# Scores ahead of the transposes in the attention loop of a hybrid decoder layer

### What does this kernel compute?

```python
h = rms_norm(x, norm_pre_g[layer])
proj = jnp.einsum('bsd,de->bse', h, w_in[layer])
q_a, k_a, v_a, g_a, f_a, q_b, k_b, v_b, g_b = jnp.split(proj, offsets, axis=-1)
log_f = jax.nn.log_sigmoid((f_a + fox_forget_b[layer]).astype(jnp.float32))
y_a = fox_attention(split_heads(q_a, 8), split_heads(k_a, 8), split_heads(v_a, 8), log_f.transpose(0, 2, 1))
y_a = merge_heads(y_a) * jax.nn.silu(g_a)
y_b = moba_attention(split_heads(q_b, 8), split_heads(k_b, 8), split_heads(v_b, 8), slopes)
y_b = merge_heads(y_b) * jax.nn.silu(g_b)
y = jnp.einsum('bse,ed->bsd', jnp.concatenate([y_a, y_b], axis=-1), w_out[layer])
x = x + rms_norm(y, norm_post_g[layer])
...
# fox: logits = q k^T * scale + F[t] - F[s], causal; moba: logits = q k^T * scale - slope * (t - s), causal
p = jax.nn.softmax(logits, axis=-1)
```

### What does the change do?

In `attend` TensorE issues the scores of pair i-1 directly behind the query, and the transposes of pair i-2 behind them. VectorE now waits for the scores (and the bias) ahead of the query's low part, and makes the low parts of the transposed probabilities behind the logits instead of ahead of them. The order of ScalarE and GpSimd is as it was, and so is TensorE's behind the last round; there VectorE waits for the scores behind both low parts instead of between them.

```diff
--- before.py
+++ after.py
@@ -611,11 +611,9 @@
                 dve.wait_ge(s_qk, i + 1)
                 dve.wait_ge(s_bias, 2 * i + 2)
 
-            def probs_low(i, scored=None):
+            def probs_low(i):
                 for n, (dst, src) in enumerate(((p_t0, pt0_ps), (p_t1, pt1_ps))):
                     dve.wait_ge(s_pthi, 2 * i + n + 1)
-                    if n and scored is not None:
-                        scores_there(scored)
                     nc.vector.tensor_tensor(dst[1][:, :, :], src, dst[0][:, :, :].bitcast(F32),
                                             ALU.subtract).then_inc(s_ptlo, 1)
 
@@ -656,12 +654,14 @@
                     dve.wait_ge(s_norm, 2 * i - 2)
                 if first == 2:
                     scores_there(i - 1)
+                if first == 0:
+                    scores_there(i - 1)
                 query_low(i, b)
-                if first == 0:
-                    probs_low(i - 2, i - 1)
                 if first != 1:
                     row_logits(i - 1, 0)
                     row_logits(i - 1, 1)
+                if first == 0:
+                    probs_low(i - 2)
                 if first != 2:
                     unit_low((2 * b + 3) % RING, QK_0 + 4 + 2 * i)
                 if first != 1:
@@ -683,7 +683,8 @@
                 for b in range(2):
                     attend(2 * it + b, b)
             unit_low(2, UNITS + 3)
-            probs_low(PAIRS - 2, PAIRS - 1)
+            probs_low(PAIRS - 2)
+            scores_there(PAIRS - 1)
             row_logits(PAIRS - 1, 0)
             row_logits(PAIRS - 1, 1)
             unit_low(3, UNITS + 4)
@@ -876,11 +877,11 @@
             def attend(i, b, loads, first=False):
                 pe.wait_ge(s_qlo, i)
                 query(i, b)
+                pe.wait_ge(s_logits, 4 * i - 4)
+                scores(i - 1, 1 - b)
                 if not first:
                     pe.wait_ge(s_ptlo, 2 * i - 4)
                 transposes(i - 2)
-                pe.wait_ge(s_logits, 4 * i - 4)
-                scores(i - 1, 1 - b)
                 key(i, b)
                 if not first:
                     pe.wait_ge(s_y, 2 * i - 4)
```

### What did one profiled run look like?

How to read it: one execution, slowest core, us unless ns; L and a number is a source line. 1 busy time by engine, 2 the same in 40 slices (tenths; PEclk the granted TensorE clock), 3 DMA queues, 4 the chain that set the end, 5 groups by cost and what they waited for, 6 DMA issues and landing times.

```text
span 153.3 us, 2820 instructions
## 1 busy us (share of the span) xinstructions
PE 143.5 (94%) x972; PEld 128.6 (84%) x972; DVE 113.3 (74%) x237; ACT 96.9 (63%) x194; POOL 57.0 (37%) x67
## 2 busy tenths in 40 slices
PE   7599999999999999999799999999999999999940
PEld 7247668889999999999799999999999888898840
DVE  0469367099999999874989888897979798220593
ACT  3577768246880699769567777677676954315430
POOL 7300000000000799406509393937456482301230
PEclk9959999999999999999999999999999999999997
DMA  3999965807879989691656374636442090000024
GB/s 51 278 411 422 408 239 206 314 10 208 307 295 395 333 291 291 219 265 78 168 178 205 137 209 137 205 139 191 138 137 84 26 318 4 0 0 0 4 105 168
DMA packets 12188, 29.04 MB, mean 189 GB/s; under 512 B 1288, under 2 KB 5392, under 8 KB 11792
## 3 DMA queue, kind: packets, MB, share of 16 engines
q1 hardware_dynamic: 11872, 27.57, 53.6%
q10 hardware_dynamic: 304, 1.32, 2.2%
HBM read 25.73 MB, written 1.06 MB: 175 GB/s over the span
## 4 chain that ended last, share of the span: by engine, by line
PE 67%; DVE 23%; ACT 3%; DMA 3%; issue 2%; DVEq 0%; SPq 0%; ACTq 0%
PE bank L752 25%; PE bank L901 13%; PE bank L768 12%; DVE w_lo L511 8%; PE bank L854 5%; DMA x_t<-in_xt 3%; PE bank L782 2%; DVE wo_lo L583 2%; DVE h L595 2%; PE bank L835 2%; PE bank L836 2%; PE bank L837 2%; DVE v L556 2%; DVE gate L591 2%; DVE h_lo L601 1%
## 5 line engine op out<-in xcount | busy, mean ns | idle before, releaser
L511 DVE TENSOR_TENSOR w_lo<-raw,w_hi 128x1024 fp32r<-128x1024 f32 x35 | 48.3, 1379 | 7.0 <-ACT w_hi L340 6.7
L340 ACT ACTIVATE w_hi<-raw 128x1024 fp32r<-128x1024 f32 x35 | 37.0, 1059 | 7.7 <-DMA raw<-in_w_units 5.3
L279 POOL TENSOR_TENSOR bias<-squares,causal 128x256 f32<-128x256 f32 (+1 forms) x8 | 21.6, 2715 | 45.4 <-DMA squares<-decay_rows_scratch 45.4
L752 PE MATMUL bank<-h_hi,w_hi 128*128 128x256 f32 x128 | 35.7, 279 | 0.2 <-DVE h_lo L601 0.2
L752 PE MATMUL bank<-h_hi,w_lo 128*128 128x256 f32 x128 | 35.6, 278 | 0.0
L752 PE MATMUL bank<-h_lo,w_hi 128*128 128x256 f32 x128 | 35.6, 278 | 0.0
L752 PEld LDWEIGHTS bank<-h_hi,w_hi 128*128 128x128 f32 x128 | 24.1, 188 | 0.9 <-DVE h_lo L601 0.4
L296 POOL TENSOR_TENSOR probs<-probs,row_inv 128x256 f32<-128x256 f32 (+1 forms) x16 | 12.9, 829 | 31.3 <-DVE row_inv L632 31.3
L752 PEld LDWEIGHTS bank<-h_lo,w_hi 128*128 128x128 f32 x128 | 24.0, 188 | 0.5
L752 PEld LDWEIGHTS bank<-h_hi,w_lo 128*128 128x128 f32 x128 | 24.2, 189 | 0.0
L426 ACT ACTIVATE probs<-logits,neg_max 128x128 f32<-128x128 f32 (+1 forms) x32 | 14.2, 445 | 8.7 <-DVE neg_max L626 8.7
(11 more groups left out here) (122 smaller groups left out, 299.8 us busy)
## 6 DMA issues: line engine op xcount, KB each, us to landing
raw<-in_w_units SPq DMA_DIRECT2D x31, 512.0 KB, 4.3
raw_out<-in_w_out SPq DMA_DIRECT2D x4, 512.0 KB, 5.1
v_pair<-v SPq DMA_DIRECT2D x8, 256.0 KB, 4.2
raw<-in_w_out SPq DMA_DIRECT2D x4, 512.0 KB, 3.4
x_t<-in_xt SPq DMA_DIRECT2D x4, 256.0 KB, 5.8
h<-in_x SPq DMA_DIRECT2D x1, 1024.0 KB, 9.6
squares<-decay_rows_scratch ACTq DMA_DIRECT2D x1, 1024.0 KB, 9.2
x_t<-in_x SPq DMA_DIRECT2D x1, 1024.0 KB, 5.1
```

The source lines that it names most:

```text
L279: last = pool.tensor_tensor(bias[:, :, lo:hi], decay[:, bass.ds(2 * i, 2), 0:hi - lo], causal[:, lo:hi].unsqueeze(1).to_broadcast((P, 2, h ...
L340: nc.scalar.activation(w[0][:, s, :], raw[:, s, :], ACT.Copy).then_inc(s_hi, 1)
L511: nc.vector.tensor_tensor(w[1][:, s, :], raw[:, s, :], w[0][:, s, :].bitcast(F32), ALU.subtract).then_inc(s_lo, 1)
L752: last = nc.tensor.matmul(dst, stationary(a, j), moving(b, j), start=n == 1, stop=n == count * len(PASSES))
```

### How fast was the old version?

| | |
|---|---|
| median of three | 156.1 us (154.41 to 156.72) |
| the profiled execution | 155.17 us, its span 153.3 us |
| TensorE (PE) busy | 143.5 us, 94% |
| VectorE (DVE) busy | 113.3 us, 74% |
| ScalarE (ACT) busy | 96.9 us, 63% |
| GpSimd (POOL) busy | 57.0 us, 37% |
| chain that ended last | PE 67%, DVE 23%, ACT 3%, DMA 3% |

### Faster or slower?

The kernel now needs 0.75% more time.

The changed kernel took 156.28 us (median of 22 runs, 154.95 to 159.24) beside 154.99 us for the kernel before (22 runs, 154.29 to 157.47). The ratio is 1.0075, with a 95% interval of 1.0047 to 1.0104: the change costs about 1.2 us (0.7 to 1.6). The medians are over all 22 runs and the ratio over the fast ones alone; five runs of the changed kernel (157.82 to 159.24 us), the profiled one of 157.82 us among them, are slow ones.

What follows compares the result with a forecast made beforehand. The prediction took TensorE to set the pace where the change acts. It summed 156.1 us before, 0.65 for the first pass's transposes and 0.2 for the late bias to about 156.9 us, range 155.4 to 158.6.

Steps and rivals of the forecast that it cites:

- the one it named first: First pass: TensorE's wait for the key's low part no longer holds the six transposes, costing about 0.65 us.
- A steady pair stays at 8.33 us, and earlier logits bring nothing.: Steady loop: a pair stays at 8.33 us; earlier logits shorten nothing, as TensorE has no wait there to lose.
- The transposes stood in a wait and now cost about 0.65 us, which isn't won back.: First pass: six transposes move behind TensorE's wait for the key's low part; about 0.65 us, not won back.
- The late bias costs 0.1 to 0.3 us in two more pairs.: Two pairs after the first pass: VectorE waits for GpSimd's late forgetting bias; 0.1 to 0.3 us more.
- About 0.6 us of slack ahead of the value products in a steady pair.: Steady pair: probabilities' low part ends some 1 us later, leaving roughly 0.6 of 1.7 us slack before value products.
- The scores start about 0.6 us earlier and the transposes end about 1.4 us later.: Loop on TensorE: scores go ahead of the six transposes, starting about 0.6 us earlier; transposes end about 1.4 us later.
- The strongest slower way, a loss in every pair.: Value products' slack overdrawn, 0.6 us lost in each of six pairs, about 160.5 us; slower by over 2%: chance 0.08.

### Why was the prediction right?

It said 156.9 us for a kernel before of 156.1 us, so 0.8 us slower; measured was a ratio of 1.0075 (1.0047 to 1.0104), about 1.2 us slower, 156.28 beside 154.99 us. That the two times lie so close is partly luck: the starting point, a median of three, was 1.1 us above the median of 22, and the cost was put some 0.4 us too low.

The main cause is the one it named first. In the first full round of the attention loop TensorE waits for the low part of the key. Before, the six transposes ran inside this wait; now they run behind it, and the wait grew from 0.78 to 1.44 us. Measured is the stretch from the scores of that round to the value products of the fifth pair, 37.38 us before. With the new order in that round alone it took 0.70 us more, with it in all rounds 1.01 us more. With TensorE's order changed alone it took 0.45 us more; the other 0.56 us came with VectorE's order, whose later low parts of the probabilities hold up the value products. Up to the last projection matmul the difference between these two kernels is less, 0.69 and 0.97 us more than before; the 0.2 us that TensorE's order alone loses behind the loop was not explained.

- **A steady pair stays at 8.33 us, and earlier logits bring nothing.** Right. The changed kernel's last period in the stretch is 8.33 us. The prediction could say so because the chain of waits before was TensorE from end to end: ScalarE's 7.6 us less of waiting for logits was turned into 8.7 us of waiting for transposes.
- **The transposes stood in a wait and now cost about 0.65 us, which isn't won back.** Right in place, somewhat large. With TensorE's order alone changed, the time from the scores' start to the first value products grew from 3.96 to 4.52 us, by 0.56 us, and the next pair won 0.13 us back (8.33 us instead of 8.46). In the changed kernel it is 4.61 us; the further 0.09 us is a wait for the probabilities' low parts, for which the prediction had no term in this round.
- **The late bias costs 0.1 to 0.3 us in two more pairs.** Right in mechanism, too small. VectorE waited 1.35 and 1.26 us for it in the two rounds. Beside the kernel before, the three pairs behind the first round lost 0.17, 0.10 and 0.08 us. Beside the kernel with TensorE's order alone (8.33, 8.32 and 8.33 us) they lost 0.30, 0.10 and 0.07 us; some 0.07 us of it belongs to the late low parts of the first round, so about 0.4 us is the bias. With the first two rounds left in the old order, 0.59 us was lost in the first round of the new one. So the terms depend on one another, which the prediction's plain sum left out; that the delay of the first round hides part of the late bias is a likely reason, not a shown one.
- **About 0.6 us of slack ahead of the value products in a steady pair.** Too large. Part of it is the reading: the 1.7 us of slack before were counted from the timeline's end of the low parts, 110.00 us, to the chain's start of the value products, 111.66 us, which the timeline has at 111.49 us, so 1.5 us. In three steady rounds of the changed kernel the value products start 0.36, 0.26 and 0.26 us behind the low parts (105.49 to 105.85, 113.92 to 114.18, 122.25 to 122.51 us); and where they do wait, they start 0.15 us behind, so 0.1 to 0.2 us is real slack. The sum did not need more, so this step did no harm. The Trainium skill (Perfetto Trace Analysis, "DVE / Act Engine Instruction (TENSOR_ADD, Activation, etc)") says that the reported end of such an instruction comes before its semaphore update has reached the other engines; the 0.15 us gap agrees with that.
- **The scores start about 0.6 us earlier and the transposes end about 1.4 us later.** Both somewhat large. Counted back from the value products of a steady round, the scores start 4.44 us ahead of them instead of 3.96, 0.48 us earlier, and the transposes 3.39 us instead of 4.53, 1.14 us later.
- **The strongest slower way, a loss in every pair.** It did not happen here, but it was close: with VectorE's new order and TensorE's old one, the value products are due some 0.5 us sooner behind the scores, every period grew to between 8.51 and 8.75 us, and the kernel took 2.1% longer (1.6 to 2.6%).

Between 0.97 us, which the changed kernel's trace shows up to the last projection matmul, and the ratio's 1.2 us lies less than its interval is wide.

### What carries over to other kernels?

Where TensorE was the chain from end to end, the new order of its work brought nothing in the steady state. So look for the rounds in which such an engine does wait, and see which independent work fills that wait now and which will after. On the other engines, follow each chain from the moved wait to the next need, with the signal's own 0.15 us, and check the rounds whose inputs come later than usual (here two, for a slower bias): that is where the order costs. Read both ends of a slack from the same view. Don't simply add up losses of the same engine in successive rounds: with TensorE's order alone, 0.13 of the 0.56 us lost in one round came back in the next.

### What did the runs show of the hardware that was not expected?

The same code ahead of the change took up to 2.2 us longer in one trace than in another (first scores at 74.11 to 76.32 us). One likely cause is VectorE beside GpSimd. In the trace of the kernel with only VectorE's order changed, GpSimd began its first bias at 46.39 us, as a transfer of 1 MB had landed after 4.9 us, and two of VectorE's operations with two inputs in on-chip memory (SBUF) took 2.35 us for the pair:

```profile
46.39 3.49 POOL L279 TENSOR_TENSOR bias<-squares,causal 128x256 f32<-128x256 f32 x2 [41.06 <-DMA squares<-decay_rows_scratch]
```

```profile
47.82 2.35 DVE L595 SCALAR_TENSOR_TENSOR h<-x_t,gpre_col,rrow 128x256 f32<-128x256 f32 x2
```

In the trace before, that transfer took 9.2 us, GpSimd began at 50.74 us, and the same pair took 0.86 us, while GpSimd's bias stretched to 12.52 us beside VectorE's other work:

```profile
50.74 12.52 POOL L279 TENSOR_TENSOR bias<-squares,causal 128x256 f32<-128x256 f32 x2 [45.40 <-DMA squares<-decay_rows_scratch]
```

```profile
47.86 0.86 DVE L595 SCALAR_TENSOR_TENSOR h<-x_t,gpre_col,rrow 128x256 f32<-128x256 f32 x2
```

The Trainium skill (SBUF — State Buffer, "SBUF: two separate sides") says that VectorE with two inputs in SBUF and a GpSimd operation that reads SBUF share a pair of ports as an exclusive lock, so that the later one waits; the 2.35 and 0.86 us agree. In these two traces the first scores start at 75.55 and 74.11 us. With the first two attention rounds left in the old order the same thing showed: a pair of 2.36 us beside GpSimd, and the first scores at 76.32 us; with TensorE's order alone changed, 0.86 us and 74.82 us. So the landing time of one transfer seems to decide 1.5 us of a kernel of 155 us, more than this change is worth; no run changed it by itself. The changed kernel's own 1.7 us ahead of the first scores are something else: all its pairs took 0.86 us, and its granted clock from 10 to 20 us was 0.77, beside 0.91 in the kernel before.
